# Mixture-of-experts items: the last regular item before the loop, passes that end one item and begin the next, and a gated tile of 128 rows

### What does this kernel compute?

```python
def hier_moe(h, w_group, b_group, w_router, b_router, w_gate, w_up, w_down):
    g_prob = jax.nn.softmax(x @ w_group + b_group, axis=-1)
    g_w, g_idx = lax.top_k(g_prob, 1)                 # one group of 4 experts
    ...
    e_prob = jax.nn.softmax(e_logits, axis=-1)        # the 4 experts of that group
    e_w, e_idx = lax.top_k(e_prob, TOP_K_IN_GROUP)    # two of them
    e_w = e_w / jnp.sum(e_w, axis=-1, keepdims=True) * g_w
    expert = g_idx * EXPERTS_PER_GROUP + e_idx
    gates = jnp.sum(jax.nn.one_hot(expert, N_EXPERTS) * e_w[..., None], axis=1)
    a = jnp.einsum('nd,edf->nef', x, w_gate)
    b = jnp.einsum('nd,edf->nef', x, w_up)
    hid = jax.nn.silu(a) * b * gates[:, :, None]
    return jnp.einsum('nef,efd->nd', hid, w_down)

for i in range(DEPTH):
    ...                                               # mixer of layer i, residual
    hp = hp + hier_moe(rms_norm(hp, norm2[i]), ...)
    hs = hs + hier_moe(rms_norm(hs, norm2[i]), ...)
```

### What does the change do?

- `gate_up` of item 15 goes ahead of the loop, and ahead of `gated_up` and `down` of item 14. Its gate and up weights are loaded without waiting for the plan.
- A pass of the loop now ends item q (`gated_up`, `down`) and begins item q+1 (`rows_up`, `gate_up`, `table_of`). `gate_up` of the next item takes its weights from the place named "idle" (`idle_more`), the down weights stay in `ew_down[1]`. The last pass begins an item that nobody ends; its weights are loaded and multiplied, its rows are gathered.
- `hid`, the gated product, is a tile of 128 rows and 128 columns instead of 64 rows and 256 columns: two VectorE operations write it, one transposition turns it.
- The one-hot tiles and `table_of` use all 128 rows of each token tile; `place` is filled with a value that matches no slot, so that rows without a token stay out.
- The load-back of the second result row of each token moves from ScalarE's queue to the queue of the sync engine; `y_second` lies in other places.

```diff
-        hid = z_flat[0:SLOT, 3328:3328 + EF]
+        hid = z_flat[:, 3328:3328 + EF // FB]
-        y_second = z_flat[:, 0:NT * D].rearrange("p (c n) -> p c n", c=NT)
+        y_second = [z_flat[:, 0:D], ws_both[:, :, :].rearrange("p a n -> p (a n)"), z_flat[:, 2 * D:3 * D]]
...
+            def idle_more(l, e, s):
+                gate, up = [t[name][l, bass.ds(e, 1)].rearrange("a (h p j) n -> p (a h) (j n)", h=2, p=P) for name in ("moe_w_gate", "moe_w_up")]
+                load(idle_in[0][0][2].rearrange("p (h n) -> p h n", h=2), gate, s)
+                for k0, k1, x in idle_in[1]:
+                    load(x, up[:, k0 // 4, (k0 % 4) * EF:(k0 % 4 + k1 - k0) * EF], s)
...
                 for q in range(BUFS, LAST):
                     expert(l, q, True)
-                sp.wait_ge(E[l]["planned"], 1)
+                sp.wait_ge(E[l]["gu"], LAST - BUFS + 1)
+                expert_in(l, LAST, [ew_in[1][:, f] for f in range(2)], E[l]["w1"])
+                sp.wait_ge(S["planned"], l + 1)
                 more = sp.value_load(n_more[0:1, 0:1], min_val=1, max_val=11)
                 with sp.Fori(0, more) as i:
...
-                    hold(E[l]["gu"], free)
-                    expert_in(l, e, [ew_in[1][:, f] for f in range(2)], E[l]["w1"])
                     hold(E[l]["dn"], free)
                     expert_down(l, e, ew_down[1], E[l]["wd1"])
+                    e_next = sp.value_load(items[0:1, bass.ds(q + 1, 1)], min_val=0, max_val=NE - 1)
+                    hold(E[l]["gu"], free + 1)
+                    idle_more(l, e_next, E[l]["more"])
...
                     load(tokbuf[0:m, c, :], y_dram[l][at:at + m, 0, :], s_yb[c])
+                    load(y_second[c][0:m, :], y_dram[l][at:at + m, 1, :], s_yb[c])
...
@@ ScalarE @@
+                gate(LAST)
                 out_rows(LAST - 1, scattered(LAST - 3)[1])
...
                     q = i + LAST
-                    gate(q)
                     out_rows(q, 16 * i + scattered(LAST - 2)[1])
...
-                    act.dma_start(y_second[0:m, c, :], y_dram[l][at:at + m, 1, :]).then_inc(s_yb[c], 16)
+                    gate(q + 1)
...
@@ VectorE @@
-                for c, (_, m) in enumerate(tok):
+                for c in range(NT):
                     for k in range(2):
-                        last = dve.tensor_scalar(hot_of(q)[0:m, c, k, :], lanes[0:m, :], slots[0:m, c, k:k + 1],
+                        last = dve.tensor_scalar(hot_of(q)[:, c, k, :], lanes[:, :], slots[:, c, k:k + 1],
...
-                    dve.scalar_tensor_tensor(out=hid, in0=PS[SLOT:2 * SLOT, 2 + u_of(q), 0:EF], scalar=found[0:SLOT, r, 2:3],
-                                             in1=silu, op0=ALU.mult, op1=ALU.mult).then_inc(el["hid"], 1)
+                    for f in range(FB):
+                        last = dve.scalar_tensor_tensor(out=hid[f * SLOT:(f + 1) * SLOT, :], in0=PS[SLOT:2 * SLOT, 2 + u_of(q), bass.ds(f, P, FB)],
+                                                        scalar=found[0:SLOT, r, 2:3], in1=silu[:, bass.ds(f, P, FB)], op0=ALU.mult, op1=ALU.mult)
+                    last.then_inc(el["hid"], 1)
...
                     q = i + LAST
+                    gated(q, LAST % RING)
+                    gated_up(q)
+                    x_tile(q + 1, q + 1)
                     dve.wait_ge(el["slid"], i + 1)
                     one_hot(l, q + 2)
                     dve.wait_ge(el["hot"], q + 3)
                     dve.tensor_scalar(slots[:, :, :], slots[:, :, :], -float(SLOT), None, ALU.add).then_inc(el["slid"], 1)
                     indices(l, q + 2, 1)
-                    gated(q, LAST % RING)
-                    gated_up(q)
-                    x_tile(q + 1, q + 1)
...
@@ TensorE @@
-                    for f in range(FB):
-                        mm = pe.transpose(PS[:, 4, f * SLOT:(f + 1) * SLOT], hid[:, bass.ds(f, P, FB)], ident[0:SLOT, 0:SLOT])
-                    mm.then_inc(el["ht"], 1)
+                    pe.transpose(PS[:, 4, 0:FB * SLOT], hid, ident).then_inc(el["ht"], 1)
...
+                gate_up(LAST, *tiles_in(LAST), LAST - 1)
                 gated_up(LAST - 1)
                 down(LAST - 1, *tiles_down(LAST - 1), LAST - 2)
...
                     q = i + LAST
-                    gate_up(q, tiles_of_kind("e1")[0], el["w1"], 32 * i + 32 * (LAST // BUFS + 1), q)
-                    table_of(q + 2)
                     gated_up(q)
                     down(q, tiles_of_kind("e1")[1], el["wd1"], 16 * i + 16 * (LAST // BUFS + 1), q)
                     rows_up(q + 1, 16 * i + gathered(LAST + 2)[1], q + 1)
+                    gate_up(q + 1, tiles_of_kind("idle")[0], el["more"], 64 * i + 64, q + 1)
+                    table_of(q + 2)
```

More of the change, by code:

```diff
@@ L25 @@
 HALF = 512
+NO_SLOT = -1048576.0
 def const_columns(T, TSA, TS):
@@ L33, in const_columns @@
                     ("ahead", 16), ("spread", TSA), ("before", P), ("limits", 4),
-                    ("expert_tri", 256), ("expert_slot", 16), ("extra_slot", 16), ("extra_items", 10),
+                    ("expert_tri", 256), ("expert_slot", 16), ("extra_slot", 16), ("extra_items", 11),
                     ("first_items", 16), ("holds", 11), ("lanes", P), ("halves", 2), ("marks", 36), ("fold", 20)):
@@ L186, in hybrid_step @@
         lanes = sb("lanes", [P, P], BF16)
-        late = tri[0:1, 0:10 * NE].rearrange("p (i e) -> p i e", i=10)
-        late_n = sb("late_n", [1, 10])
-        items = sb("items", [1, NE + 10], I32)
+        late = tri[0:1, 0:11 * NE].rearrange("p (i e) -> p i e", i=11)
+        late_n = sb("late_n", [1, 11])
+        items = sb("items", [1, NE + 11], I32)
         holds = sb("holds", [1, 11], I32)
@@ L281, in hybrid_step @@
             kt kt_dve kt_act sc sn dbias dexp dnorm dpt dpt_act dpt_dve pv pv_sb new_v o_sb ot q_set
-            y_sum y_out held""".split()
+            y_sum planned held""".split()
         S = {n: sem("s_" + n) for n in names}
-        E = [{n: sem(f"e{l}_{n}") for n in """slid planned xt xt_sb gu silued hid ht ht_sb dn y_sb hot tab idx moved
+        E = [{n: sem(f"e{l}_{n}") for n in """slid more xt xt_sb gu silued hid ht ht_sb dn y_sb hot tab idx moved
               in0 in1 w0 w1 wd0 wd1 sc0 sc1""".split()} for l in range(DEPTH)]
@@ L600, in _ @@
             sp.wait_ge(S["y_sum"], 1)
-            sp.dma_start(o["ys"].rearrange("b t d -> (b t) d"), tokbuf[0:TSA, CH, :]).then_inc(S["y_out"], 16)
+            sp.dma_start(o["ys"].rearrange("b t d -> (b t) d"), tokbuf[0:TSA, CH, :]).then_inc(S["rows_out"], 16)
             for c in range(CH):
                 sp.wait_ge(S["y_sum"], c + 2)
-                sp.dma_start(o["yp"].rearrange("a (c p) d -> p (a c) d", p=P)[:, c, :], tokbuf[:, c, :]).then_inc(S["y_out"], 16)
-            sp.wait_ge(S["y_out"], 16 * NT)
-            sp.wait_ge(S["rows_out"], 80)
+                sp.dma_start(o["yp"].rearrange("a (c p) d -> p (a c) d", p=P)[:, c, :], tokbuf[:, c, :]).then_inc(S["rows_out"], 16)
+            sp.wait_ge(S["rows_out"], 80 + 16 * NT)
         @block.gpsimd
@@ L612, in _ @@
                 pool.memset(tile[:, :], value).then_inc(S["fill"], 1)
-            for tile in (lg, place, past_slot):
-                pool.memset(tile[:, :, :], 0.0).then_inc(S["fill"], 1)
+            for tile, value in ((lg, 0.0), (place, NO_SLOT), (past_slot, 0.0)):
+                pool.memset(tile[:, :, :], value).then_inc(S["fill"], 1)
             pool.wait_ge(S["const_in"], 32)
@@ L656, in experts @@
                 scatter(LAST - 1, (LAST - 1) % RING, (LAST - 1) % 2)
-                pool.wait_ge(E[l]["planned"], 1)
+                pool.wait_ge(S["planned"], l + 1)
                 more = pool.value_load(n_more[0:1, 0:1], min_val=1, max_val=11)
@@ L671, in experts @@
                 pool.sem_inc(S["held"], 1)
+                hold(E[l]["gu"], more + NE)
             experts(0)
@@ L792, in experts @@
                 el = E[l]
-                def hold(s, value):
-                    act.wait_ge(s, value)
-                    act.sem_inc(S["held"], 1)
                 def gate(q):
@@ L821, in experts @@
                         out_rows(q - 1, scattered(q - 3)[1])
+                gate(LAST)
                 out_rows(LAST - 1, scattered(LAST - 3)[1])
-                act.wait_ge(el["planned"], 1)
+                act.wait_ge(S["planned"], l + 1)
                 more = act.value_load(n_more[0:1, 0:1], min_val=1, max_val=11)
@@ L1117, in plan_items @@
                 link(dve.tensor_tensor(extra_at[:, :], extra_at[:, :], extra[:, :], ALU.add))
-                link(dve.tensor_tensor(late[:, :, :], extra_at[0:1, :].unsqueeze(1).to_broadcast([1, 10, NE]),
-                                       cst[0:1, cols["extra_items"]].unsqueeze(2).to_broadcast([1, 10, NE]), ALU.is_le))
+                link(dve.tensor_tensor(late[:, :, :], extra_at[0:1, :].unsqueeze(1).to_broadcast([1, 11, NE]),
+                                       cst[0:1, cols["extra_items"]].unsqueeze(2).to_broadcast([1, 11, NE]), ALU.is_le))
```

(25 more changed lines are left out.)

### What does the profiler show before the change?

The page is one execution under the profiler, slowest core; times in us unless marked ns, Lnnn a source line. Parts: engine busy times, 40 slices in busy tenths (PEclk is TensorE's granted clock), DMA queues, the critical chain, the costliest instruction groups (busy, mean ns, idle before and its releaser), DMA issues. The chain is left out here.

```text
span 667.0 us, 11373 instructions
## 1 busy us (share of the span) xinstructions
PE 606.6 (91%) x4137; PEld 414.2 (62%) x4137; DVE 274.4 (41%) x827; ACT 144.8 (22%) x325; POOL 117.2 (18%) x175
## 2 busy tenths in 40 slices
PE   9999999998999998599999999885999699999860
PEld 8777787765656565476666776574776455555430
DVE  3121331165443422725775777440014454433224
ACT  4212110170111111321111554421017111111100
POOL 1000000001323232005222312230000122323210
PEclk9999999998999999799999999999899799999985
DMA  8988016088999990999323776889948879999345
GB/s 314 337 301 335 1 46 278 4 339 327 387 410 407 412 363 35 346 387 355 126 68 123 260 249 215 259 300 394 415 160 314 344 291 411 407 412 410 139 179 213
DMA packets 63093, 184.61 MB, mean 277 GB/s; under 512 B 12366, under 2 KB 13056, under 8 KB 59326
## 3 DMA queue, kind: packets, MB, share of 16 engines
q1 hardware_dynamic: 51294, 153.17, 60.7%
q0 software_dynamic: 10400, 26.00, 11.1%
q10 hardware_dynamic: 1344, 4.72, 1.8%
HBM read 178.45 MB, written 13.50 MB: 288 GB/s over the span
## 5 line engine op out<-in xcount | busy, mean ns | idle before, releaser
L1447 PE MATMUL PS<-hT,half_b 128*128 128x288 f32 x384 | 100.5, 418 | 3.3 <-DMA half_b<-in_b_w_o 3.3
L1447 PEld LDWEIGHTS PS<-hT,half_b 128*128 128x128 f32 x384 | 73.6, 195 | 25.7 <-issue 4.8
L634 POOL DMA_INDIRECT zT<-h_rows,where x33 | 34.1, 1033 | 233.2 <-DMA h_rows<-tokbuf 203.5
L1447 PE MATMUL PS<-hT,half_a 128*128 128x288 f32 x256 | 66.4, 413 | 0.0
L639 POOL DMA_INDIRECT y_rows<-zT,where x33 | 33.4, 1013 | 150.5 <-ACT zT L810 145.5
L1447 PEld LDWEIGHTS PS<-hT,half_a 128*128 128x128 f32 x256 | 47.3, 190 | 16.8 <-DVE zT L1293 2.8
L1576 PE MATMUL PS<-ew_in,zT 128*64 128x256 f32 x416 | 50.4, 398 | 4.2 <-DMA ew_in<-in_moe_w_up 2.9
L1144 DVE COPY zT<-PS 128x128 f32<-128x128 f32 x33 | 9.6, 292 | 107.4 <-PE PS L1587 101.8
L1576 PEld LDWEIGHTS PS<-ew_in,zT 128*64 128x64 f32 x416 | 33.2, 144 | 23.0 <-issue 11.3
L810 ACT COPY zT<-PS 128x512 f32<-128x512 f32 x33 | 19.3, 585 | 95.5 <-PE PS L1598 95.5
L1074 DVE TENSOR_SCALAR zT<-lanes,slots 128x128 bf16<-128x128 bf16 (+1 forms) x222 | 38.7, 247 | 1.8 <-DVE slots L1177 1.3
(11 more groups left out here) (332 smaller groups left out, 929.1 us busy)
## 6 DMA issues: line engine op xcount, KB each, us to landing
ew_in<-in_moe_w_gate SPq DMA_DIRECT2D x13, 1024.0 KB, 12.7
ew_in<-in_moe_w_up SPq DMA_DIRECT2D x13, 1024.0 KB, 15.4
ew_down<-in_moe_w_down SPq DMA_DIRECT2D x13, 1024.0 KB, 16.2
half_b<-in_moe_w_gate SPq DMA_DIRECT2D x6, 1024.0 KB
half_b<-in_moe_w_up SPq DMA_DIRECT2D x6, 1024.0 KB
half_b<-in_moe_w_down SPq DMA_DIRECT2D x6, 1024.0 KB, 10.7
half_a<-in_moe_w_gate SPq DMA_DIRECT2D x6, 1024.0 KB, 12.4
half_a<-in_moe_w_up SPq DMA_DIRECT2D x6, 1024.0 KB, 13.8
```

The lines of the kernel that those rows point to most:

```text
L634: pool.indirect_dma_start(out=x_slots[:, u, :], out_offset=None, in_=h_dram.rearrange("t (h n) -> (t h) n", h=2), in_offset=bass.IndirectO ...
L1447: mm = pe.matmul(PS[:, bank, 0:T], w[:, k, col:col + P], src[:, k, :], start=(k == 0), stop=(k == KT - 1))
```

### What were the times without the change?

| what | value |
|---|---|
| time before, median of 3 runs | 671.87 us (670.67 to 674.02) |
| profiled execution: its own time, and its span | 668.72 us, 667.0 us |
| TensorE (PE) busy | 606.6 us, 91% |
| VectorE (DVE) busy | 274.4 us, 41% |
| ScalarE (ACT) busy | 144.8 us, 22% |
| GpSimd (POOL) busy | 117.2 us, 18% |
| granted TensorE clock, mean | 0.963 |
| DMA | 184.61 MB, mean 277 GB/s |
| DMA queues q1 / q0 / q10, share of 16 engines | 60.7% / 11.1% / 1.8% |

### What did the forecast say?

TensorE was taken to set the pace in the unrolled items; -4.8 + 2.2 + 2.3 = -0.3 us, within the noise, leaning slightly lower to 671.0 us, range 666.5 to 675.0.

### Did it help?

New time over old: 1.0043, so close to no change.

The changed kernel takes 674.09 us, the median of 20 runs (669.59 to 677.04), against 671.0 us for the kernel before, also 20 runs (667.06 to 674.64). The ratio is 1.0043, 95% interval 1.0025 to 1.0062: slower by 0.4%. The profiled executions lie further apart (674.86 and 668.72 us) than the medians, so sums over the two traces come out near +6 us and not +3.

The account below looks back on a forecast made before the run.

Parts of the forecast that it names:

- the unrolled items: Some 28 unrolled items on TensorE's path, each saving one transposition of two, 0.15 to 0.19 us: about -4.8 us.
- the unused multiplication of the last pass: Loop's end: VectorE's indices wait for a table behind the unused `gate_up`; sums start +2.2 us (layer 1), +2.3 us (layer 0).
- the start of the extra item: Layer 1's second loop pass: weights early, but the gather lands at about 638, so multiplication starts about as before; nothing gained.
- the price of an item: Unrolled items: one transposition fewer saves 0.15 to 0.19 us; the pair holds TensorE 0.38 us, four full ones take 0.75.
- hidden under TensorE: Unrolled items: the 128-row tables, like the second VectorE operation per item, hide under TensorE and cost nothing.
- the late gather: Layer 1: `down` of item 14 moves about 3.7 us later; the gather behind its scatter lands at about 638.

### Why was the prediction wrong?

The forecast was 671.0 us, slightly below the 671.87 us that it started from: -4.8 us for the unrolled items, +4.5 us for the unused multiplication of the last pass, and nothing for the start of the extra item. The kernel took 674.09 us against 671.0, ratio 1.0043, so it became slower. The unrolled items gained twice what was forecast. The ends of the layers lost 16.4 us in the traces where 4.5 were forecast, and 12.3 of these 16.4 went away when the order of items 14 and 15 was put back, which the forecast had priced at nothing. That the number came within 3.1 us is luck: the two errors point opposite ways.

**The main cause.** The changed kernel is slower because `gate_up` of item 15 stands ahead of `gated_up` and `down` of item 14. With only that order put back, and all else of the change kept, it took 663.91 us, ratio 0.9873. The order costs 1.7%. The tiles and tables of 128 rows alone gain 1.5% (663.25 us, ratio 0.985), and the rest of the change adds nothing that these runs resolve. GpSimd issues its gathers and scatters in order, and the gather of item 16 stands behind the scatter of item 14. With item 14's end moved behind a whole `gate_up`, that gather went out in layer 1 14.8 us after the transposition of item 13 instead of 8.5, and TensorE stood 5.98 us for it instead of 0.49. The 6.3 us of delay are the 3.67 us of that `gate_up` and the 2.60 us that it waited for its weights. The gather itself was hardly quicker in the better order (5.16 us from issue to use, against 5.56): it was hidden, because it went out while TensorE was still at work on item 15. The Trainium skill, page "PSUM — Partial Sum Buffer", section "Engine vs sequencer instructions", calls GpSimd's queue strict FIFO; the trace agrees, the gather starts 1.73 us behind the scatter in the changed kernel and 1.74 us in the one before.

**Unrolled items, forecast -4.8 us, measured -10.** The step that failed is the price of an item: 0.15 to 0.19 us was forecast, from the pair of transpositions against one of a denser group. It measured 0.40 us (6.30 instead of 6.70 us), 10.07 us in all over 26 intervals. With the transposition alone an item takes 6.48 us instead of 6.70, so that part is 0.22. The other 0.18 is the table product with 128 rows in its last token tile instead of 32, which the prediction dismissed as hidden under TensorE, although the table is work of TensorE itself. The Trainium skill, page "TensorEngine Tiling (Array Packing)", section "Key Properties", says that changing the tiling mode drains TensorE. The rows agree in direction, and no more: products of 64 and of 32 rows stood between products of 128, and where they became 128 rows the start of the next group came 0.16 to 0.22 us sooner. No run here separates the drain from the second transposition's own work.

**Start of the extra item, forecast no gain and no loss.** The prediction saw the late gather and put its landing at 638 us; TensorE used it from 638.46. That agreement is luck: the unrolled items end 3.65 us earlier now (618.10 instead of 621.75), and against them the gather went out 5.9 us later than before where 3.7 were forecast, since `gate_up` of item 15 first stood 2.60 us for its own weights, a wait that the forecast did not have. The step that failed is the comparison with the old start of the multiplication by its absolute time. A start at 640.37 instead of 639.21 looks like nothing, and is a loss of 4.8 us against the unrolled items that precede it. A term that is "unchanged" in absolute time behind a stage that got faster is a loss of that stage's gain.

**Last pass, forecast +2.2 and +2.3 us.** The mechanism is in the trace: the sum of layer 1 starts at 662.87 us, right behind the copies that follow the table of the unused multiplication, with the first load back issued at 655.23. Its terms were too small. The forecast let that multiplication start when its weights land, at 652, and take 5.1 us; it started at 655.19, behind rows whose gather TensorE stood 2.52 us for, and took 6.1 us at a granted clock of 0.58, so the sum came at 662.87 instead of 658.6. What it costs the kernel is not settled by that picture. With the table ahead of the unused multiplication the changed kernel took 670.5 us, ratio 0.9973 against 1.0043, so the order of the table was worth some 4 to 5 us there. With item 14 put first as well it took 663.09 against 663.91 us, no measurable difference: part of the wait is then set by the loads back.

**What was not foreseen.** With faster items TensorE reaches item 15 before its weights land: it waits 2.2 us in layer 0, where the multiplication behind took 5.36 us at a granted clock of 0.68, and 2.6 in layer 1, where it took 3.67 us at 1.00. With the tiles of before and the new loop alone there is no such wait and the loss is still 10.4 us (682.7 against 672.26), so it is not the main cause. That ratio, 1.0147, times the 0.985 of the tiles alone would be 0.9995, and the whole change came to 1.0043. The half per cent between them may be this wait, but the intervals do not resolve it.

**Where the loop's gain went.** With the end of item 14 put back ahead, the whole change is worth as much as the tiles alone (663.91 and 663.25 us). The early weights shorten the extra item of layer 1: its multiplication starts 15.2 us after item 13's transposition, and 17.4 us after it with the old loop. Yet the ends of the layers are 29.40 and 42.79 us, against 27.71 and 41.03 with the old loop, so it is lost again behind that. With the table put ahead of the unused multiplication as well they are 28.22 and 40.09 us in one trace, which points at that multiplication. Its 2 MB of weights in each layer and the loads back on one queue were not tried apart, so their share is not shown.

### What carries over to other kernels?

When a multiplication is moved ahead of the end of an earlier item, follow that earlier item to the last queue its result passes through, and ask what stands behind it there: here a gather of the next item behind a scatter, on a queue that keeps its order. Measure the parts of a mixed change alone: two small edits gained 1.5%, one reordering cost 1.7%, and the whole moved by 0.4%. Price a small product by the distance to the start of the next group on its engine, not by its own duration, and look at products with fewer than 128 rows between products of 128. When a stage becomes faster, count the start of the next one from its end, not from the clock.

### What did the runs show of the hardware?

A gather was usable 2.2 us after its issue or more than 5 us after it, and the long ones came with busy DMA engines. In the changed kernel's layer 1 it was issued 0.16 us behind a 1 MB weight load, and TensorE could use it 5.56 us after its issue began (632.90 to 638.46, DMA engines 61% busy). The gather for the unused item shows both: in layer 0, with the engines 11% busy, it took 2.21 us (261.54 to 263.75), and in layer 1, with the weights of the unused multiplication under way and the engines 88% busy, 5.79 us (647.55 to 653.34). A load issued right ahead is not needed for that: with item 14 put first the gather of layer 1 took 5.16 us (622.19 to 627.35, 40% busy), and the last weight load ahead of it had been issued 11.8 us earlier. No run changed the load on the DMA engines alone.

TensorE's granted clock fell behind some of the stretches in which it had stood still. These are windows of the changed kernel: unrolled items, the gap before the gathered rows of layer 0 are used, the unused multiplication behind it, and the extra item's multiplication of layer 1, behind its 5.98 us of standing. The columns are us, busy time of PE, PEld, DVE, ACT and POOL with instructions in brackets, PEclk (granted clock), DMA share and GB/s:

```profile
163.37:245.26 81.89, 81.89 (x665) 47.20 (x663) 39.92 (x164) 12.52 (x26) 25.52 (x25) 1.00 0.98 385
...
261.00:263.75 2.75, 0.00 (x0) 0.00 (x1) 0.00 (x0) 0.57 (x1) 1.90 (x2) 1.00 0.25 91
265.28:271.80 6.52, 6.52 (x32) 3.51 (x32) 1.10 (x7) 0.00 (x0) 0.00 (x0) 0.54 0.66 217
...
640.37:645.40 5.03, 5.03 (x32) 2.85 (x32) 1.09 (x7) 0.00 (x0) 0.00 (x0) 0.71 0.00 0
```

The 32 products of the unused `gate_up` took 6.52 us at a granted clock of 0.54, close to the lower level of 1.2 GHz, behind 2.75 us without a product. With item 14 put first TensorE stood only 0.8 us ahead of the 32 products of layer 1's extra item; there the clock was 1.00 and they took 3.62 us. So a wait on this path can cost more than its own length, here up to 2.9 us more in the multiplication behind it. Not every one does: behind 2.60 us of standing, `gate_up` of item 15 in the changed kernel's layer 1 took 3.67 us at 1.00. And with item 14 put first the unused multiplication of layer 1 still took 6.6 us at 0.54, though the two waits right ahead of it were 0.68 and 0.78 us: the `down` before it had already taken 3.68 instead of 1.94 us.
